# A hybrid attention and recurrence layer: some weights multiplied without a split, new orders of work, and mean squares from the transposed tokens

## The edit

- iq, hq, aq, hg, ag, o0 and o1 are no longer split. Each step is one plain float32 matmul of the loaded chunk, with the own 64 rows (float32) as stationary operand; even steps write partitions 0 to 63 of the bank, odd ones 64 to 127. What sums the two halves afterwards stays. Their copies, subtractions and the split of the mixed rows go.
- The mean squares come from the transposed tokens: ScalarE squares each of the 8 blocks, VectorE adds them, TensorE sums over partitions ("ms"). The row-wise load of the tokens goes.
- The norm's weight is a 529th column of the transposed tokens; small tables come in one load ("wide").
- The plans of all engines are new.

```diff
+UNSPLIT = OWN_ONLY + OUT
@@ plan of TensorE, parts
-iq 0, R 1, iq 1-7
+iq 0-1, R 1, ikw 6, iq 2-6, hf 0 1 0, iq 7
-hq 0, hf 0 1 6, kiT, hf 0 1 7, hf 1 0 2, hq 1
+hq 0, hf 0 0 6, hq 1, hf 1 0 6
-asum, o0 0-1, qT ag, mixAT, o0 2, o1 0-1, o0 3, o1 2, o0 4-6, o1 3, o0 7, o1 4-7
+o1 0, asum, o1 1-2, qT ag, mixAT, o0 0-7, o1 3-7
...
-HIGH_SLOT, HIGH_TURN, HIGH_FORMER = slots_of(SPLIT)
+HIGH_SLOT, HIGH_TURN, HIGH_FORMER = slots_of(SPLIT, [c for c in CHUNKS if c[0] not in UNSPLIT])
...
+    if kind == "sq":                                   # ScalarE
+        act.activation(squares_x[:, n % 2, :] if n else sum_x[:], xT[:, k, 0:NT], ACT.Square).then_inc(sq.sem, 1)
-    act.activation(hT_hi[:, k, :], xT[:, k, :], ACT.Copy, scale=gain_x[:, k:k + 1]).then_inc(hhi.sem, 1)
+    act.activation(hT_hi[:, k, :], xT[:, k, 0:NT], ACT.Copy, scale=xT[:, k, NT:NT + 1]).then_inc(hhi.sem, 1)
...
+    dve.tensor_scalar(hT_own[:, k, :], xT[:, k, OWN0:NT], gain, None, ALU.mult).then_inc(s_own, 1)
+    dve.tensor_tensor(sum_x[:], sum_x[:], squares_x[:, n % 2, :], ALU.add).then_inc(sqsum.sem, 1)
...
+    if g in UNSPLIT:                                   # TensorE
+        a = mixed[:, row_chunk(g, k) // 4, row_chunk(g, k) % 4, :] if g in OUT else hT_own[:, k, :]
+        side = SIDES[k % 2][1]
+        ins = pe.matmul(b[side, :], a, raw(c)[:, w], start=k < 2, stop=k >= KC - 2)
+        if last:
+            ins.then_inc(banks(u).sem, 1)
+        return ins, c
...
-    a = (mixT if g in OUT else hT_own)[:, row_chunk(g, k), :]
+    a = hT_pair[:, k, :]
     pe.matmul(b, a, m_hi, start=first, stop=False)
     w_low()
     ins = pe.matmul(b, a, m_lo, start=False, stop=last)
```

More of the change, by code:

```diff
@@ L35 @@
 KQ = KC // QUARTERS
-LOADED, SPLIT, XS = 10, 8, 4
+LOADED, SPLIT = 10, 8
+NTG = NT + 2
 LEVELS = 6
@@ L46 @@
 IKW = 72
+CONSTS = 558
 COLUMNS = {"hi": 3656, "ikw": 2560, "iq": 2048, "hf": 3144, "hq": 2632, "ak": 512, "aq": 0, "av": 1024, "hg": 4168,
@@ L91, in tables @@
         kept.append((s // (2 * m) == t // (2 * m)) & (s < mid) & (t >= mid))
+    wide = np.zeros((P, CONSTS), np.float32)
+    wide[:, 0:128] = slot.reshape(P, 128)
+    wide[:, 128:160] = np.concatenate([own, own]).reshape(P, 32)
+    wide[:, 160:288] = np.tile(np.eye(OWN, dtype=np.float32), (2, 2))
+    wide[:, 288:416] = np.eye(P, dtype=np.float32)
     return {
         "t_kcos": np.concatenate([k_cos, k_cos]), "t_ksin": np.concatenate([k_sin, k_sin]),
-        "t_slot": np.ascontiguousarray(slot), "t_own": np.ascontiguousarray(np.concatenate([own, own])),
@@ L95, in tables @@
-        "t_admit": admit, "t_pad": pad, "t_kept": np.stack(kept, 1).astype(np.float32),
-        "t_ident": np.eye(P, dtype=np.float32), "t_fold": np.tile(np.eye(OWN, dtype=np.float32), (2, 2)),
+        "t_wide": wide, "t_admit": admit, "t_pad": pad, "t_kept": np.stack(kept, 1).astype(np.uint8),
     }
 PE_PLAN = """
-hi 1 0, hi 3 0-1, hi 1 1, hi 0 0, hi 2 0, hi 0 1-3, hi 1 2, hi 2 1, hi 1 3-4, hi 3 2-3, hi 2 2, hi 0 4, hi 3 4
-hi 2 3-5, hi 1 5, hi 0 5, hi 4 0-1, hi 1 6-7, hi 3 5, hi 4 2, hi 0 6, hi 4 3, R 0, hi 4 4, hi 3 6-7, hi 0 7, hi 4 5
@@ L119 @@
-probT_own, probT 1, pv 0, av 3 5, av 4 5, av 3 6, ag 0, av 4 6, ag 1-2, probT 2, av 3 7, av 4 7, ag 3, pv 1
-probT 3, pv 2, pv 3, pv_own, ag 4-7, asum, o0 0-1, qT ag, mixAT, o0 2, o1 0-1, o0 3, o1 2, o0 4-6, o1 3, o0 7
-o1 4-7
+hi 1 0, hi 0 0, hi 2 0, hi 1 1, hi 3 0, hi 2 3, hi 0 3, hi 3 2, hi 0 1, hi 1 2-3, hi 3 3, hi 1 5, hi 2 4, hi 3 4
+hi 1 4, hi 2 1, hi 0 5, hi 2 2, hi 0 4, hi 0 2, hi 2 5, hi 0 6, hi 3 6, ms, hi 1 6, hi 0 7, hi 3 1, hi 2 6
+hi 4 0, hi 4 3, hi 4 2, hi 4 1, hi 4 5, hi 4 4, hi 1 7, hi 4 6-7, hi 2 7, ikw 0, hi 3 5, hi 3 7, R 0, ikw 1
@@ new lines @@
+ikw 4-5, iq 0-1, R 1, ikw 6, iq 2-6, hf 0 1 0, iq 7, ikw 3, ikw 2, ikw 7, hf 0 0 0-1, hf 0 0 3, ikT, qT iq
+hf 0 1 3, hf 1 0 0, hf 1 0 2, hf 0 1 2, hf 1 0 4, hf 0 1 1, hf 0 1 5, hf 0 0 4, hf 0 1 6, hq 0, hf 0 0 6, hq 1
+hf 1 0 6, hf 0 0 2, hf 0 0 5, hf 0 1 4, hf 0 0 7, hf 1 0 1, hf 0 1 7, kiT, hq 2, hf 1 0 3, hf 1 1 0, hf 1 1 2
+hf 1 0 5, index 0, index 1, hf 1 0 7, hf 2 0 0, hf 1 1 1, hf 2 0 3, hf 1 1 6, index 2, hf 2 0 6, hf 1 1 4, hq 3
+index 3, hf 2 0 1, hq 4, hf 2 1 0, hf 1 1 3, hf 2 1 2, hf 2 1 5, hf 1 1 5, hf 1 1 7, hf 2 0 2, hf 2 1 3
@@ new lines @@
+hf 2 0 5, hf 2 0 4, hq 5, hf 2 0 7, hf 2 1 6, hf 3 0 0, hf 3 0 4, hf 3 0 1, hf 3 1 0, hf 3 1 3, hf 3 1 2
+hf 2 1 1, hf 3 0 2, hf 3 1 4, hf 2 1 4, hf 3 1 5, hf 2 1 7, hf 3 0 6, hf 3 0 5, hf 3 0 3, hf 3 0 7, hf 3 1 1
+hf 3 1 6-7, ak 0 0 0, hq 6, ak 0 1 0, ak 0 0 1, hq 7, ak 0 0 4, ak 0 1 4, ak 0 1 3, ak 0 1 5, ak 0 1 2, ak 0 0 5
+qT hq, aq 0, ak 0 1 1, aq 1, ak 1 0 0, ak 0 0 3, ak 1 0 4, kdT 1, ak 0 0 2, kdT 0, ak 1 0 2, ak 1 0 5, ak 0 0 6
+kdT 3, kdT 2, ak 1 0 6, aq 2, ak 0 0 7, ak 0 1 6, state 0, state 1, ak 1 0 1, state 2, ak 0 1 7, piece 0, aq 3
@@ new lines @@
+state 3, ak 1 1 0, ak 1 1 6, ak 1 1 5, ak 1 0 3, ak 2 0 0, ak 1 0 7, aq 4, ak 2 0 5, ak 1 1 2, piece 1, ak 1 1 1
+ak 1 1 4, piece 2, piece 3, ak 2 0 1, aq 5, ak 2 0 2, aq 6, ak 2 1 0, ak 1 1 3, ak 1 1 7, piece 4, ak 2 1 6
+ak 2 1 4, ak 2 0 6, piece 5, ak 2 0 3, piece 6, aq 7, ak 3 0 0-1, ak 3 0 3, ak 2 1 3, ak 2 0 4, ak 2 0 7
+ak 2 1 2, ak 2 1 5, ak 2 1 1, ak 2 1 7, ak 3 1 0, hout, ak 3 1 6, ak 3 0 6, av 0 0, ak 3 0 5, ak 3 1 3, ak 3 1 2
+ak 3 0 4, ak 3 1 4, ak 3 0 2, ak 3 1 5, qT aq, ak 3 0 7, ak 3 1 1, av 0 3, av 0 1, ak 3 1 7, av 0 2, av 0 4
@@ new lines @@
+av 1 0, av 0 6, av 2 0, av 0 5, hg 0, av 2 1, av 1 6, av 1 3, score 0, av 0 7, av 1 4, av 2 2, av 1 2, av 3 0
+hg 1, score 1, hg 2, av 1 5, av 3 4, av 2 3, av 1 1, hg 3-4, av 2 5, av 1 7, hg 5, score 2, av 3 2-3, hg 6-7
+av 4 0, score 3, av 4 6, qT hg, av 4 2, ag 0, av 4 5, av 4 1, av 2 4, probT 0, av 3 5-6, av 2 6, probT_own
+av 2 7, probT 1, av 4 4, mixHT, av 4 3, pv 0, av 3 1, ag 1, av 4 7, ag 2-3, probT 2, av 3 7, probT 3, pv 1, pv 2
+pv 3, pv_own, ag 4-7, o1 0, asum, o1 1-2, qT ag, mixAT, o0 0-7, o1 3-7
@@ L134 @@
-probT 3, high o0 2, high o0 1, attn, out ag, high o1 2, qT ag, mix 0, high o1 3, low 0, low 1, final 0, final 1
+high hi 1, hT 0, sq 0, high hi 0, hT 1, sq 1, hT 3, sq 3, high hi 2, hT 2, sq 2, high hi 3, hT 4, sq 4, hT 5
+sq 5, high hi 4, high ikw 0, hT 6, sq 6, hT 7, sq 7, high hf 2, out hi 1, high hf 1, out hi 4, R 0, high hf 0
+R 1, out hi 0, out hi 3, out hi 2, out iq, floor, high hf 3, ikT, qT iq, kiT, high ak 1, index 0, index 1
+high ak 0, spread 0, index 2, index 3, summed, spread 1, high ak 2, spread 2, spread 3, out hq, high ak 3, qT hq
@@ L135 @@
+logs, kdT 1, kdT 0, kdT 3, kdT 2, decays, out ak 0 0, high av 1, qexp, out ak 0 1, S, high av 0, out ak 1 0
+out ak 1 1, kswap 0, out ak 2 0, out aq, high av 2, high av 3, out ak 2 1, hout, out ak 3 0, qT aq, ksplit 0
+out ak 3 1, ksplit 1, kswap 1, out av 0, biases, ksplit 2, ksplit 3, score 0, score 1, out av 1, out hg, score 2
+score 3, qT hg, probT 0, probT_own, out av 2, probT 1, out av 4, probT 2, out av 3, probT 3, attn, out ag, qT ag
+low 0, low 1, final 0, final 1
 """
 DVE_PLAN = """
-lo hi 0, hT 0, hT 1, lo hi 1, lo hi 2, hT 2, hT 3, lo hi 3, hT 4, hT 5, lo hi 4, hT 6, hT 7, lo iq 2, lo ikw 0
@@ L138 @@
[L138 to L147, removed]
@@ L148 @@
-final 1
+lo hi 1, hT 0, sq 0, lo hi 0, sq 1, hT 1, hT 3, lo hi 2, sq 3, hT 2, sq 2, lo hi 3, sq 4, hT 4, sq 5, hT 5
+lo hi 4, sq 6, lo ikw 0, hT 6, sq 7, ms, hT 7, lo hf 2, own hi, lo hf 0, lo hf 1, floor, rope iq, ikmul, lo hf 3
+ikvar, floor2, iktwo, qT iq, mulf 0 1, mulf 0 0, kiT, index 0, mulf 1 0, index 1, lo ak 0, gate 0, index 2
+index 3, mulf 1 1, summed, find 0, mulf 2 0, take 0, gate 1, find 1, mulf 2 1, take 1, find 2, mulf 3 0, take 2
+mulf 3 1, gate 2, gate 3, qT hq, find 3, lo ak 3, take 3, sums, find 4, decays, take 4, find 5, take 5, find 6
@@ new lines @@
+gated 0, take 6, gated 1, gated 2, gated 3, find 7, take 7, find 8, gated 4, piece 0, piece 1, take 8, piece 2
+find 9, piece 3, take 9, gated 5, find 10, take 10, find 11, piece 4, lo av 0, piece 5, piece 6, qinf, take 11
+find 12, take 12, find 13, take 13, rope aq, find 14, take 14, find 15, krope 0, ksplit 0, krope 1, take 15
+biases, qT aq, ksplit 1, score 0, krope 2, ksplit 2, krope 3, score 1, ksplit 3, hnorm, score 2, score 3, qT hg
+mix 1, own av, attn, asum, qT ag, mix 0, final 0, final 1
@@ L156 @@
[L156 to L159, removed]
+w hi 1, xT 0, w hi 0, xT 3, xT 1, w hi 2, w hi 3, xT 2, xT 5, xT 4, w hi 4, w ikw 0, xT 6, xT 7, wide, w iq 0
+w hf 2, w hf 1, w hf 0, w iq 2, w iq 1, kept, w iq 3, w hf 3, w hq 3, w hq 0, w hq 1, w hq 2, w ak 1, w ak 0
@@ L160 @@
+pad, admit, w aq 2, w aq 0, w ak 2, w hg 2, w ak 3, w aq 1, w av 1, w av 0, w av 3, rotations, w aq 3, w hg 0
+w av 2, w o1 1, w hg 1, w ag 2, w hg 3, w ag 1, w o1 0, w ag 0, w o0 0, w o1 3, w o0 1, residual, w ag 3, w o1 2
+w o0 2, w o0 3
 """
@@ L203, with slots_of @@
     LAST_USE[chunk_of(proj_step[1], proj_step[4])] = at
-def slots_of(count):
+def slots_of(count, chunks):
     held, slot, turn, former = [None] * count, {}, {}, {}
-    for c in CHUNKS:
+    for c in chunks:
```

(192 more changed lines are left out.)

53 lines of the change are left out of this document (10 added, 43 removed).

## The computation

```
h = concat(16 meta tokens, 512 tokens)                 # 528 x 1024, float32
n = h * rsqrt(mean(h*h) + eps) * mix_norm
aq, ak, av, ag, iq, ik, iw, hq, hf, hi, hg = split(n @ w_in)
o_attn = sparse_attention(aq, ak, av, iq, ik, iw)      # an indexer picks the top 128 keys
o_hgrn = gated_recurrence(hq, hf, hi)                  # 4 heads, state 128 x 128
mixed  = concat(rms(o_attn) * silu(ag), rms(o_hgrn) * silu(hg))
out    = rms(h + mixed @ w_out) * final_norm
```

## Baseline

| What | Before |
|---|---|
| time, median of 3 runs | 199.28 us (198.97 to 204.25) |
| span of the profiled execution, slowest core | 196.8 us (cores: 194.1 to 196.8) |
| granted TensorE clock, mean of the cores | 0.975 to 0.985 |
| TensorE busy | 172.0 us (87%), 1032 matmuls |
| VectorE busy | 137.8 us (70%) |
| ScalarE busy | 105.9 us (54%) |
| GpSimd busy | 44.5 us (23%) |
| rounding copies w_hi, ScalarE | 46, 46.1 us |
| subtractions w_lo, VectorE and GpSimd | 38, 46.0 us and 8, 21.1 us |
| moved by DMA | 30.50 MB, mean 155 GB/s |
| first matmul starts | 10.93 us |

### One profiled run, no edit

The page is one execution under the profiler, slowest core; times in us unless marked ns, Lnnn a source line. Parts: engine busy times, 40 slices in busy tenths (PEclk is TensorE's granted clock), DMA queues, the critical chain, the costliest instruction groups (busy, mean ns, idle before and its releaser), DMA issues.

```text
span 196.8 us, 2887 instructions; the slowest of 8 cores (194.1 to 196.8 us)
## 1 busy us (share of the span) xinstructions
PE 172.0 (87%) x1032; PEld 145.3 (74%) x1032; DVE 137.8 (70%) x238; ACT 105.9 (54%) x164; POOL 44.5 (23%) x46
## 2 busy tenths in 40 slices
PE   0079998999699999995999999999999999998940
PEld 0047776777499889984999898798887887797730
DVE  0064363252989999989999959998559769278861
ACT  2087485839852535485792413079414966784351
POOL 4004108000020500040050293912370004001020
PEclk9999999999999999997599999999999999999996
DMA  6799999597960420559130322234500755576002
GB/s 158 241 297 245 231 364 309 171 320 273 257 210 2 129 84 3 201 170 342 39 107 0 110 108 47 87 104 139 202 14 3 245 182 213 169 189 180 0 0 53
DMA packets 10877, 30.50 MB, mean 155 GB/s; under 512 B 2208, under 2 KB 2784, under 8 KB 10864
## 3 DMA queue, kind: packets, MB, share of 16 engines
q1 hardware_dynamic: 10736, 30.06, 49.6%
q10 hardware_dynamic: 128, 0.27, 0.8%
HBM read 29.79 MB, written 0.26 MB: 153 GB/s over the span
## 4 chain that ended last, share of the span: by engine, by line
PE 60%; DMA 14%; DVE 9%; issue 5%; SPq 5%; ACT 3%; POOL 1%; POOLq 0%; DVEq 0%; ACTq 0%
PE psum L1164 12%; PE psum L1167 11%; PE psum L1170 11%; DMA x_t<-tokens 8%; DMA w_raw<-w_chunks 6%; PE psum L1212 6%; PE psum L1214 6%; SPq L528 5%; PE psum L1160 4%; DVE w_lo L513 3%; PE psum L1304 2%; PE psum L1290 2%; PE psum L1341 2%; PE psum L1259 2%; DVE small L920 1%
## 5 line engine op out<-in xcount | busy, mean ns | idle before, releaser
L513 DVE TENSOR_TENSOR w_lo<-w_raw,w_hi 128x1024 fp32r<-128x1024 f32 (+2 forms) x38 | 46.0, 1229 | 26.6 <-ACT w_hi L683 26.6
L683 ACT ACTIVATE w_hi<-w_raw 128x1024 fp32r<-128x1024 f32 (+2 forms) x46 | 46.1, 1026 | 17.3 <-DMA w_raw<-w_chunks 8.3
L1164 PE MATMUL psum<-hT_hi,w_hi 128*128 128x264 f32 (+1 forms) x136 | 41.0, 301 | 0.5 <-DVE f L901 0.5
L1170 PE MATMUL psum<-hT_hi,w_lo 128*128 128x264 f32 (+1 forms) x136 | 39.9, 293 | 0.6 <-DVE w_lo L513 0.6
L1167 PE MATMUL psum<-hT_lo,w_hi 128*128 128x264 f32 (+1 forms) x136 | 39.9, 293 | 0.0
L513 POOL TENSOR_TENSOR w_lo<-w_raw,w_hi 128x1024 fp32r<-128x1024 f32 x8 | 21.1, 2639 | 82.3 <-ACT w_hi L683 82.3
L1164 PE MATMUL psum<-w_hi,hT_hi 128*128 128x512 f32 (+1 forms) x64 | 26.6, 416 | 10.9 <-ACT w_hi L683 10.9
L1164 PEld LDWEIGHTS psum<-hT_hi,w_hi 128*128 128x128 f32 (+1 forms) x136 | 25.7, 189 | 2.8 <-DVE f L901 0.7
L1167 PEld LDWEIGHTS psum<-hT_lo,w_hi 128*128 128x128 f32 (+1 forms) x136 | 25.6, 189 | 1.6
L1170 PEld LDWEIGHTS psum<-hT_hi,w_lo 128*128 128x128 f32 (+1 forms) x136 | 25.5, 188 | 1.5 <-DVE w_lo L513 0.8
L1167 PE MATMUL psum<-w_lo,hT_hi 128*128 128x512 f32 (+1 forms) x64 | 26.3, 410 | 0.0
(11 more groups left out here) (187 smaller groups left out, 264.4 us busy)
## 6 DMA issues: line engine op xcount, KB each, us to landing
w_raw<-w_chunks SPq DMA_DIRECT2D x43, 512.0 KB, 5.5
xT<-tokens_t SPq DMA_DIRECT2D x8, 264.0 KB, 9.1
x_t<-tokens SPq DMA_DIRECT2D x3, 512.0 KB, 15.5
w_raw<-w_first SPq DMA_DIRECT2D x2, 256.0 KB, 5.1
x_t<-tokens SPq DMA_DIRECT2D x2, 256.0 KB, 11.7
x_t<-tokens SPq DMA_DIRECT2D x1, 320.0 KB, 15.2
w_raw<-w_ik SPq DMA_DIRECT2D x1, 288.0 KB, 8.6
kcos<-t_kcos SPq DMA_DIRECT2D x1, 264.0 KB, 6.4
```

Source lines behind the costliest of these rows:

```text
L513: return eng.tensor_tensor(low_part(c), raw(c), high_part(c).bitcast(F32), ALU.subtract)
L683: act.activation(high_part(c), raw(c), ACT.Copy).then_inc(whi.sem, 1)
L1164: pe.matmul(dst, a_hi, m_hi, start=first, stop=False)
L1170: return pe.matmul(dst, a_lo, m_hi, start=False, stop=last)
```

## Forecast, written ahead of the run

TensorE was taken to bound the kernel nearly everywhere. From 199.3 us, 11 us more float32 work less 5.5 us coming back gave about 205 us, range 190 to 217.

## Measured

The edit cost 5.3% of the run time.

| What | Before | After |
|---|---|---|
| time, median | 199.31 us | 209.34 us (208.08 to 210.82) |
| ratio | | 1.0533, 95% interval 1.0445 to 1.0621 |
| span of the profiled execution, slowest core | 196.8 us | 207.5 us |
| first matmul starts | 10.93 us | 7.20 us |
| TensorE busy | 172.0 us | 188.9 us |

The change makes the kernel 5.3% slower, although three engines work less and the first matmul starts 3.7 us earlier.

A forecast was written before the change was run, and what follows sets the result against it.

The forecast's parts named there:

- TensorE sets the time, and the freed engines bring little: Nearly everywhere TensorE bounds the kernel; freed ScalarE and VectorE time (28 of 46 rounding copies, as many subtractions) lies mostly off its path.
- The price of a float32 matmul of 512 columns: In the 56 replaced pairs: 0.87 us if columns set it, perhaps as low as the rounded pair's 0.46 us.
- neighbours on different halves overlap: Plain float32 matmuls on alternating halves of TensorE's array could overlap, at 0.43 us each instead of 0.87 us.
- The sum of the float32 work: 56 plain float32 matmuls at 0.66 us in the mean: 37 us, 11 us more than the rounded pairs' 26 us.
- about 25 steps alone: Of the 56 plain float32 matmuls, about 25 stand alone between other work and cost 0.87 us each.
- What comes back: Savings at the start, in stalls and at the end, taken off the forecast as 5.5 us.
- an earlier first matmul: At the kernel's start: without the tokens' second load, the first matmul starts perhaps 1.5 us earlier.
- stalls and clock: Between 80 and 100 us, 2.6 us idle and a 0.83 clock shrink: about 4 us back there and elsewhere.
- The strongest way to the other side: Halves overlap everywhere or wide float32 runs at the pair's price: about 193 us; faster by over 2% had 0.38.

## Looking back

### Why the prediction was right, and where its sum was off

**The main cause.** The change replaces 56 pairs of rounded matmuls, 0.46 us a pair, by 56 plain float32 matmuls (steps). One of them works in one half of TensorE's columns for 0.87 us; two that write different halves run at the same time, but in the new order 23 of the 56 stand alone. So the 56 steps take 41 turns of 0.87 us, where a turn holds one step or two side by side, and 28 would do. Moving fifteen of them beside their partners, and nothing else, brought the kernel from 209.3 to 195.7 us (ratios to the kernel before 1.0418 and 0.9785), that is from slower to about 2% faster than it was before the change (interval of the ratio 0.9656 to 0.9914). The unsplit weights alone, in the old order, took 214.53 us where the old kernel took 203.93 us, and 14.8 us more by the spans of cores with like clock.

**TensorE sets the time, and the freed engines bring little: right.** ScalarE and VectorE were each freed of about 29 us. The kernel before with only the unsplit weights, all of them in pairs, has that freedom too and took 1.0153 of the time before.

**The price of a float32 matmul of 512 columns: right.** The prediction took 0.87 us where it stands alone and 0.43 us where halves overlap, from a 128-column matmul's 0.22 us, and left open that the weights' load and not the columns set those 0.22 us. Thirteen steps in a row took 6.2 us, seven turns of 0.87. So four times the columns took four times as long; with 64 columns a matmul still takes 0.21 us, so the rule does not hold for short ones, and that the 128-column price could be scaled up was not known beforehand. The Trainium skill, FP8 and Floating Point Precision, section TensorE Precision Notes, puts true float32 at four passes through the array; the trace agrees, with 0.87 us against the 0.23 us from start to start of a rounded matmul with as many columns.

**That neighbours on different halves overlap: right.** Two steps took 1.01 us, one alone 1.01 us; with both steps of a pair put on the same half, two took 1.86 us. The Trainium skill, TensorEngine Tiling (Array Packing), section Tiling Modes, says that tiles of the array run matmuls in parallel and that a change of the tiling mode drains TensorE; the runs agree on the first. The second fits the later start ahead of a stretch of half-width steps, 0.21 us instead of 0.12 after a rounded matmul of 264 columns, which full-width float32 matmuls do not show; no run here separates it from other causes. The later start behind a stretch is no price of the halves, as full-width float32 matmuls have it too. In the kernel before (start us, length, line, operation, shapes, records):

```profile
180.35 0.39 PE L1214 MATMUL psum<-w_lo,mixT 128*128 128x512 f32 x1
180.58 1.00 PE L1259 MATMUL psum<-fold,rows 128*128 128x64 f32 x8
...
182.28 0.47 PE L1212 MATMUL psum<-w_hi,mixT 128*128 128x512 f32 x1
182.60 0.39 PE L1214 MATMUL psum<-w_lo,mixT 128*128 128x512 f32 x1
```

The rounded matmul ahead starts its successor after the usual 0.23 us, the one behind after 0.32 us.

**The sum of the float32 work: the step that was mis-sized.** The prediction took 0.66 us a step in the mean, 37 us, 11 us more than the pairs. Its own count of about 25 steps alone gives 0.63 us and 35 us (25 at 0.87 and 31 at 0.43); the count was good, as 41 turns are 36 us. It left out what a stretch, a row of such steps between other matmuls, costs at its ends: 0.14 us in it, and 0.09 and 0.1 us at the rounded matmuls before and after it. By the measured prices the 56 steps cost 41 turns of 0.87 us and 31 stretches of 0.34 us, 46 us, 20 us more than the 26 us of the pairs.

**What comes back: mis-sized too, the other way.** Expected were 1.5 us from an earlier first matmul, 4 us from stalls and clock, under 1 us at the end. The first matmul starts 3.7 us earlier. TensorE's idle time between its first and last matmul falls from 6.2 to 4.2 us. Before, it ran at half clock from 92 to 98 us, after a stretch in which it was busy for only 1.7 of 4 us; now it is busy all through there at the full clock. The engines by stretch, before and (last line) after:

```profile
88.00:90.00 2.00, 1.21 (x10) 1.05 (x10) 1.93 (x4) 0.90 (x2) 0.00 (x0) 1.00 1.03 281
90.00:92.00 2.00, 0.48 (x4) 0.26 (x3) 1.97 (x3) 0.80 (x2) 0.00 (x0) 0.82 0.89 316
92.00:94.00 2.00, 1.74 (x9) 1.66 (x10) 1.76 (x5) 1.97 (x4) 0.00 (x0) 0.50 0.91 371
94.00:96.00 2.00, 2.00 (x9) 1.65 (x9) 2.00 (x11) 0.88 (x3) 0.00 (x0) 0.50 0.08 27
96.00:98.00 2.00, 2.00 (x11) 1.95 (x10) 2.00 (x10) 2.00 (x3) 0.00 (x0) 0.50 0.00 0
...
92.00:98.00 6.00, 6.00 (x37) 4.17 (x36) 4.45 (x8) 3.62 (x6) 0.00 (x0) 1.00 0.77 207
```

By an estimate this is worth about 3 us, half of the 5.7 us of work at half clock. The end is 0.4 us shorter. The mean squares add 1.1 us of TensorE time (29.58 to 30.67 us), which the prediction had not counted. The spans add up: busy 188.9 - 172.0 = +16.9, first matmul -3.7, idle -2.0, end -0.4, together +10.8 us against 207.5 - 196.8 = +10.7. Of the +16.9, float32 +20.2, mean squares +1.1 and the clock -3 make +18.3; the 1.4 us between stay unassigned.

So both terms were too small, 11 for 20 and 5.5 for some 9, and 205 us stood for 209.3 us, within the range of 190 to 217 us. The price and the overlap were right; that the sum came within 4 us is partly luck, as the two errors go opposite ways.

**The strongest way to the other side was real.** The prediction named overlap of the halves everywhere, with 193 us. With all steps in pairs the kernel took 0.9785 of the kernel before, 195 us on the scale of 199.3 us. So the order of fifteen steps decided between the two outcomes to which the prediction gave 0.48 (slower) and 0.38 (faster).

### What to carry to other kernels

A float32 matmul that fills half of TensorE's columns had no price of its own here: it cost a full turn alone and half of one beside a partner on the other half, so an order of work has to move such matmuls as pairs, and a schedule that prices each step alone can scatter them. Count also the ends of every stretch of another kind of matmul, here 0.34 us each, against the 0.46 us of the pair of rounded matmuls that a step replaces. Where TensorE sets the time, as here, freed time on ScalarE and VectorE is worth only the TensorE waits, and the half clock behind them, that it removes; read those first.

### What the runs showed that was not expected

A partner need not be of the same kind. In the changed kernel a single float32 step of aq on the upper half (odd) overlapped with small matmuls of the recurrence, 64 columns wide on the lower half; its timeline (start us, length, line, operation, shapes, records):

```profile
107.68 0.64 PE L1178 MATMUL psum<-w_raw,hT_own 128*64 128x512 f32 x1
107.74 0.34 PE L1298 MATMUL psum<-hqT,kk 128*64 128x64 f32 x3
108.16 0.59 PE L1178 MATMUL psum<-w_raw,hT_own 128*64 128x512 f32 x1
108.69 1.16 PE L1284 MATMUL psum<-hv,k_end 128*128 128x128 f32 x8
```

The halves do not wait for each other in the order of the program. The step of aq stands behind these small matmuls in TensorE's list, and yet it starts at 107.68 us, before their last three records at 107.74 us. And with both steps of a pair put on the same half, four steps issued as two on one half and then two on the other took 1.87 us, two turns of 0.87 us, where starts in program order would need three, some 2.7 us. The Trainium skill, TensorE: Matmul & The Clock Gate, Part 3: Packing small matmuls, says that matmuls start and end strictly in program order; this run differs, and the measurement decides for float32 steps on two halves.
